# Weight ring of 13 slots instead of 11, in the space of GpSimd's DMA descriptors

### What does this kernel compute?

```python
h = rms_norm(x, attn_norm)
proj = h @ w_in                       # 1024 x 6928
qa, ka, va, qb, kb, vb, qg, kg, vg, a_low, r_gate, gates = split(proj)
y_a = sliding_window_attention(rope(norm(qa)), rope(norm(ka)), va, sinks)
y_b = moba_attention(rope(norm(qb)), rope(norm(kb)), vb)
y_c = rms_norm(gla_attention(qg, kg, vg, log_alpha(a_low))) * silu(r_gate)
g = sigmoid(gates)                    # three gates, 1024 columns each
x = x + (g0 * (y_a @ w_swa) + g1 * (y_b @ w_moba) + g2 * (y_c @ w_gla)) @ w_out
h = rms_norm(x, ffn_norm)
x = x + (silu(h @ w_gate) * (h @ w_up)) @ w_down      # 2816 hidden columns
```

### What does the change do?

The number of ring slots goes from 11 to 13. The ring begins at byte 384 of each partition instead of 16512, and the program asks for 256 bytes of scratch for the descriptors of dynamic DMAs in place of the default. All tiles behind the ring move up by 256 bytes (2 x 8192 - 16128). Chunk 13, in place of chunk 11, is the first that waits for TensorE.

```diff
-SLOTS = 11
+SLOTS = 13
+
+SCRATCH = 256
...
-        R_RING = 16512
+        R_RING = 384
+        assert nc.sbuf_base <= R_RING, nc.sbuf_base
         R_H = R_RING + SLOTS * CHUNK
...
-        assert off[0] <= 229376, off[0]
+        assert off[0] <= nc.sbuf_top, off[0]
...
-    nc = bass.Bass("TRN2", target_bir_lowering=False)
+    nc = bass.Bass("TRN2", target_bir_lowering=False, dynamic_dma_scratch_size=SCRATCH)
```

### What does the profiler show before the change?

One profiled execution on the slowest core, in us unless ns is written; L12 is line 12 of the kernel. 1 busy time (PEld: TensorE's weight loads), 2 busy tenths in 40 slices (PEclk: granted clock), 3 DMA queues, 4 the chain that ended last, 5 costly groups with the idle time before them and its releaser, 6 DMA issues.

```text
span 245.1 us, 3883 instructions; the slowest of 8 cores (240.0 to 245.1 us)
## 1 busy us (share of the span) xinstructions
PE 225.4 (92%) x1317; PEld 133.6 (55%) x1317; DVE 101.5 (41%) x273; ACT 69.2 (28%) x135; POOL 8.3 (3%) x34
## 2 busy tenths in 40 slices
PE   6699999999799999998999999999999999966663
PEld 5699878534748888343438887655333334312110
DVE  1686897538899972166542221232041211101001
ACT  0779320717864242385211223000110100000000
POOL 6600000000000000000000000000000000000000
PEclk9799999999999999999999999999999999999999
DMA  5999999999999999799999999999999999999961
GB/s 128 275 283 305 318 352 334 352 325 345 352 329 353 337 348 304 221 255 314 310 329 336 356 332 342 340 340 345 340 346 326 347 325 323 349 334 350 337 263 44
DMA packets 13555, 76.84 MB, mean 314 GB/s; under 512 B 1760, under 2 KB 2272, under 8 KB 6112
## 3 DMA queue, kind: packets, MB, share of 16 engines
q1 hardware_dynamic: 13104, 76.33, 93.5%
q10 hardware_dynamic: 432, 0.27, 0.5%
HBM read 76.33 MB, written 0.26 MB: 313 GB/s over the span
## 4 chain that ended last, share of the span: by engine, by line
PE 63%; DMA 16%; SPq 8%; ACT 6%; DVE 4%; issue 2%; DVEq 0%; ACTq 0%
PE PS L934 33%; PE PS L980 18%; DMA ring<-in_weights 14%; SPq L383 8%; PE PS L991 4%; DMA gcol<-in_attn_gain 2%; ACT pm L551 1%; ACT whi L468 1%; ACT pw L555 1%; PE PS L1042 1%; PE PS L1217 1%; DVE ring_lo L645 1%; PE PS L1057 1%; PE PS L1186 1%; PE PS L1227 1%
## 5 line engine op out<-in xcount | busy, mean ns | idle before, releaser
L980 PE MATMUL PS<-ring,hO 128*64 128x512 f32 (+1 forms) x176 | 73.1, 567 | 0.0
L981 PE MATMUL PS<-ring,hO 128*64 128x512 f32 (+1 forms) x176 | 73.1, 567 | 0.0
L980 PEld LDWEIGHTS PS<-ring,hO 128*64 128x64 f32 x176 | 23.1, 137 | 40.7 <-issue 40.5
L934 PE MATMUL PS<-whi,hT_h 128*128 128x512 f32 (+2 forms) x144 | 39.3, 368 | 3.0 <-ACT whi L468 3.0
L934 PE MATMUL PS<-ring_lo,hT_h 128*128 128x512 f32 (+2 forms) x144 | 38.3, 362 | 1.4 <-DVE ring_lo L645 1.2
L934 PE MATMUL PS<-whi,hT_l 128*128 128x512 f32 (+2 forms) x144 | 38.2, 361 | 0.0
L468 ACT ACTIVATE whi<-ring 128x512 fp32r<-128x512 f32 (+2 forms) x40 | 20.4, 541 | 33.8 <-PE PS L934 21.3
L934 PEld LDWEIGHTS PS<-whi,hT_h 128*128 128x128 f32 x144 | 25.1, 193 | 7.9 <-issue 4.9
L645 DVE TENSOR_TENSOR ring_lo<-ring,whi 128x512 fp32r<-128x512 f32 (+2 forms) x40 | 22.4, 594 | 16.3 <-ACT whi L468 15.6
L934 PEld LDWEIGHTS PS<-ring_lo,hT_h 128*128 128x128 f32 x144 | 26.0, 195 | 5.8 <-issue 1.9
L934 PEld LDWEIGHTS PS<-whi,hT_l 128*128 128x128 f32 x144 | 25.9, 193 | 3.8
(11 more groups left out here) (263 smaller groups left out, 236.1 us busy)
## 6 DMA issues: line engine op xcount, KB each, us to landing
ring<-in_weights SPq DMA_DIRECT2D x58, 1024.0 KB, 20.9
ring<-in_weights SPq DMA_DIRECT2D x12, 768.0 KB, 25.5
xT<-in_x_T SPq DMA_DIRECT2D x8, 256.0 KB, 7.2
ring<-in_weights SPq DMA_DIRECT2D x4, 512.0 KB, 11.1
ring<-in_weights SPq DMA_DIRECT2D x4, 272.0 KB, 7.2
kmask<-in_key_bias ACTq DMA_DIRECT2D x1, 256.0 KB, 6.7
x_ab<-in_x_own SPq DMA_DIRECT2D x1, 256.0 KB, 13.0
out<-x_ab SPq DMA_DIRECT2D x2, 128.0 KB, 1.8
```

What stands on the lines that cost most here:

```text
L934: return mm(PS[:, KV_BANK[name][j], c0:c0 + w], (hT_l if part == 1 else hT_h)[:, k, rows], weights_, start=k == 0 and part == 0 and not (s ...
L980: mm(PS[0:OWN, BANK[name], 0:a], lhs, slot_of(name, k, 0, a), start=k == 0, stop=k == kt - 1)
L981: mm(PS[OWN:P, BANK[name], 0:a], lhs, slot_of(name, k, a, w), start=k == 0, stop=k == kt - 1).then_inc(pe_steps, 1)
```

### What were the times without the change?

| | |
|---|---|
| time, median of 3 runs | 247.4 us (247.11 to 247.74) |
| the profiled execution's own time | 246.71 us |
| its span, slowest of 8 cores | 245.1 us (240.0 to 245.1) |
| PE busy | 225.4 us, 92% of the span |
| DVE, ACT, POOL busy | 101.5, 69.2, 8.3 us |
| HBM read | 76.33 MB, 313 GB/s over the span |
| chain that ended last | PE 63%, DMA 16%, SyncE's queue 8%, ACT 6%, DVE 4% |
| weight chunks of 1 MB, issue to landing (median) | 20.9 us |
| PE waits for weights in the ring (L980, in all) | 7.3 us in 8 waits |
| GpSimd DMA | none is issued in the kernel |

### What happened to the run time?

Faster: a run takes 1.1% less time than it did.

The kernel after took 244.84 us (median of 5 runs, 244.12 to 245.64), the kernel before 247.4 us on the same chip: a ratio of 0.9894 with a 95% interval from 0.9869 to 0.9918, 2.6 us faster. A second measurement of it on another occasion (run 5 of the experiments) gave 0.9807, interval 0.9742 to 0.9873. Ratios and ranges of time leave out executions in which one die was disturbed.

The account below looks back on a forecast made before the run. The prediction took the finish of the weight stream as the bound: 247.4 us minus 3.2 us (2.2 us idle engines, about 1 us low rate) gives 244.2, put at 244.3 us, between 242.3 and 247.0.

Parts of the forecast that it names:

- the end of the kernel is the end of the weight stream: At the tail: after the last weight transfer only about two microseconds of matmuls remain before the additions and the store.
- the hole: Weight stream, 96 to 104 us: DMA share falls to 0.53, then 0.93, while SyncE waits 12.8 us for one slot.
- two more slots carry it over: Ring: two more slots let the stream run 2 MB ahead, about 6 us at 340 GB/s, longer than the hole.
- can follow a stream that ends earlier: TensorE near the end: its 7.3 us of waiting for the ring is more than the predicted gain.
- the idle engines: DMA engines standing still from 96 to 104 us: 1.9 + 0.3 = 2.2 us, all taken as gain.
- the low rate behind them: Stretches behind the hole at 268 and 248 GB/s against 305 to 340: about 1 us recovered, called a guess.
- The way to the other side: Stream rate shared between cores: one per cent less over 230 us costs 2.3 us, about 248.5 us; chance of slower 0.06.

Follow-up runs that it names:

- run 5: The kernel after, unchanged (13 slots), measured again beside the kernel before on another occasion: ratio 0.9807, 242.72 to 243.25 us.
- run 2: 12 ring slots in place of 13, everything else as in the kernel after: ratio to the kernel before 0.9836, 242.96 to 244.02 us.

### Why was the prediction right?

The forecast was 244.3 us; measured were 244.84 us, and 242.96 us in the second measurement of the same kernel.

**The cause was the one named.** The forecast held that the end of the kernel is the end of the weight stream, that the stream stands still once, from about 97 to 101 us (here called the hole), because SyncE has no free slot while TensorE works through the panel vg, and that two more slots carry it over. That is shown: with 13 slots only in that part of the stream the kernel took 0.9828 of the time before, with 13 slots everywhere else 1.0008, and with the new addresses and the small scratch but 11 slots 0.9978. The DMA share from 97 to 104 us, a mean of the eight cores, was 0.68 before, 1.00 after, and 0.68 again where the two slots were withheld. SyncE's wait for that slot is 12.8 us before and 12.7 us after; only what is queued ahead of it grew. The forecast also held that TensorE, which waits for weights only near the end, can follow a stream that ends earlier. That held too: all its waits for weights come after 212 us, 9.2 us before (7.3 us at the line that the forecast took and 1.9 us at another) and 5.4 us after.

**The size: one term was too small, and another was missing.** The sum took 2.2 us for the idle engines and 1 us for the low rate behind them. Of the idle time, 2.2 us is right as a mean too: 7 us x (1.00 - 0.68). It differs by core, up to about 4 us on core 0, counted from 90 us on. The low rate was worth more: from 104 to 124 us the mean rose from 303 to 340 GB/s, and 20 us x 37 GB/s is 0.74 MB, 2.2 us of stream. Some 0.3 us more came before 97 us. Counted in bytes from 90 to 124 us, the stream gained 1.6 MB, that is 4.8 us at 340 GB/s.

The mean span of the cores fell by only 2.7 us, and the traces show where the other 2.1 us went. In all other stretches up to 230 us, taken together, the kernel after moved 0.6% fewer bytes, which is about 1.1 us. The largest losses are from 124 to 160 us (339 to 334 GB/s) and from 212 to 230 us (339 to 332 GB/s); these two stretches are lower in every kernel with 13 slots at the hole than in those with the hole. The loss from 30 to 60 us (335 to 329 GB/s) was not there when the same kernel was measured again (333 GB/s). The other 1.0 us went because the 16 DMA engines finish less evenly. Their idle time in the last 12 us of the stream, worked out from the packets as a mean of eight cores, is 1.6 us before and 2.6 us after. Kernels with the hole had 1.5 to 1.7 us, those with 13 slots there 2.2 to 2.6 us, and 12 slots 1.8 us. It does not go with the depth of the ring at the end: the kernel with 13 slots only around the hole has as many slots at the end as the kernel before, and 2.2 us; the one with 13 slots everywhere else has as many as the kernel after, and 1.5 us. This fits engines that are brought back into step by standing still together, but no run shows that step itself.

So the term for the low rate was mis-sized (1 us in place of 2.2 us), and one term was missing, what is given back (2.1 us). That the forecast came within 0.6 us of the first measurement is in part luck: the two errors partly cancelled. The sum of 3.2 us lies between the measured gains, 1.1% (2.6 us) and 1.9% (4.8 us), without its parts being right.

**The slowest core and the mean.** In the two profiled executions the slowest core's span fell by 1.9 us and the mean by 2.7 us. That is one execution of each, and over more of them it is the other way: in 15 executions of the kernel before, the mean span was 242.9 us and the slowest core's 245.5 us, and in 4 with 13 slots only around the hole 239.7 and 241.5 us, so 3.2 us less for the mean and 4.0 us for the slowest.

What sets the cores apart is the start. Between 4 and 12 us one core of each pair (0 and 1, 2 and 3, 4 and 5, 6 and 7) gets about 280 GB/s and its neighbour about 170. Windows of cores 6 and 7 of the kernel after:

```profile
core 6 of [0, 1, 2, 3, 4, 5, 6, 7], span 243.2 us
...
4.00:12.00 8.00, 5.59 (x28) 5.20 (x28) 2.57 (x5) 4.09 (x6) 4.84 (x17) 0.79 0.98 180
230.00:236.00 6.00, 4.14 (x18) 1.37 (x20) 0.00 (x0) 0.00 (x0) 0.00 (x0) 1.00 0.68 258
```

```profile
core 7 of [0, 1, 2, 3, 4, 5, 6, 7], span 239.1 us
...
4.00:12.00 8.00, 5.62 (x30) 5.46 (x30) 3.90 (x7) 5.57 (x10) 5.91 (x17) 0.79 0.99 273
230.00:236.00 6.00, 4.31 (x19) 1.15 (x16) 0.00 (x0) 0.00 (x0) 0.00 (x0) 1.00 0.22 87
```

Core 7 is 0.74 MB ahead at 12 us (8 us x 93 GB/s), and at 230 us it has 0.5 MB of its stream left where core 6 has 1.5 MB (6 us x 87 and 258 GB/s). In the kernel before, core 0 lost such a start in the hole and core 3 kept it. Both had nearly 280 GB/s at first, but the share from 97 to 104 us was 0.58 on the one and 0.84 on the other:

```profile
core 0 of [0, 1, 2, 3, 4, 5, 6, 7], span 244.8 us
...
4.00:12.00 8.00, 5.66 (x39) 5.20 (x39) 4.33 (x7) 5.61 (x10) 5.64 (x18) 1.00 1.01 279
97.00:104.00 7.00, 7.00 (x38) 2.89 (x36) 0.76 (x2) 3.07 (x5) 0.00 (x0) 1.00 0.58 174
```

```profile
core 3 of [0, 1, 2, 3, 4, 5, 6, 7], span 240.0 us
...
4.00:12.00 8.00, 6.15 (x34) 5.89 (x34) 4.19 (x7) 5.90 (x10) 5.81 (x17) 1.00 1.01 276
97.00:104.00 7.00, 7.00 (x40) 1.92 (x37) 1.96 (x4) 3.13 (x6) 0.00 (x0) 1.00 0.84 316
```

In the kernel after, the early cores end at 238.3 to 240.1 us, and the late starters end at 242.3 to 243.2 us and set the metric. With the hole the early cores were mostly ahead as well: with the new addresses and the small scratch but 11 slots, the early ones of cores 2 to 7 ended at 239.9 to 241.2 us and the late ones at 243.9 to 245.3 us (cores 0 and 1 had started evenly). So the spread between the cores goes mostly with the start, with the hole and without it.

**The way to the other side.** The forecast's counter-case was a stream rate shared between cores: a fuller queue everywhere, paid with one per cent of rate. The rate did fall by 1.5 to 2% in some stretches, but rose in others (334 to 340 GB/s from 185 to 212 us), 0.6% less in all outside the hole, and the bytes won in the stretch of the hole outweighed it. The Trainium skill (HBM Reference, Specifications (TRN2)) puts the share of a core whose neighbour also streams at about 358 GB/s; by the windows from 30 to 230 us, 90 to 124 us left out, the kernels before and after lie a little below that, at 329 to 343 GB/s as means of the eight cores.

**The room.** No DMA is issued from GpSimd in this kernel, and the scratch went from about 16 KB to 256 bytes per partition at no cost (0.9978 with 11 slots). The Trainium skill (DMA: Bandwidth & Descriptors, SWDGE vs HWDGE vs iDMA) says that transfers issued from SyncE and ScalarE do not use the descriptor rings in SBUF; the run with 11 slots in the new layout agrees, as far as its time can show it.

### What carries over to other kernels?

When a stream of transfers sets the end, look for the moments in which its share falls below one and ask which wait of the issuing engine precedes them; the wait itself may stay as it is, if enough is queued ahead of it. Extra buffers need to exist only in that stretch, and here one would have done: 12 slots were as fast as 13 within the measurement. Count the gain in bytes over the hole and the stretch behind it, and expect to give a part of it back: here 4.8 us were won around the hole and 2.7 us were left at the end, because the rate elsewhere was a little lower and the DMA engines finished less evenly.

### What did the runs show of the hardware?

- After the stream had run dry, packets were slower for some 20 us, though the DMA share was near one. The 8 KB packets took about 430 ns (mean of the cores, 97 to 112 us) against 384 ns with 13 slots, and the rate from 104 to 124 us was 303 to 313 GB/s in the three kernels with the hole, 326 with 12 slots, where it had hardly run dry, and 340 with 13. A share of one is not full speed.
- A short queue alone does not make packets slow. With three weight transfers issued and not yet landed, an 8 KB packet took 481 ns from 104 to 112 us in the kernel before, but 380 ns from 124 to 160 us in the same kernel, and 383 ns from 104 to 112 us in the kernel after (worked out from the packets and from when the transfers were issued and landed). Why they are slow behind the hole, no run here shows.
- Of each pair of neighbouring cores one gets about 280 GB/s and the other about 170 from 4 to 12 us, in every kernel profiled (only cores 6 and 7 of the kernel before, and 0 and 1 with the layout alone, had nearly equal rates). Which one it is changes from run to run. Together they move 420 to 490 GB/s there, far under the 680 GB/s of later, so it is not the steady limit of the pair. The cause was not tried.
- The 16 DMA engines of a core end the stream unevenly, and more so with no stop on the way: up to about 3.5 us of idle time, as a mean of the engines of one core, in the last 12 us.
